# State-space drives with u stationary, E moving and the result transposed, and layer 1's imaginary E tables turned by VectorE

## The diff under test

The drives swap their operands: a block of `u4` (64 columns) is stationary and a block of E (128 columns) moves, and two blocks fill the two partition halves of one result. The result now has time chunks on the partitions, so ScalarE copies it from PSUM to `dlT` and TensorE transposes it back into PSUM, where VectorE's rotation reads it as before. In layer 1 VectorE turns the imaginary tables by 32x32 transposes straight from `Ei` into `ETi`, one quarter in each of the steps 6 to 9 of the preceding feed-forward block; TensorE's 16 transposes and the four copies of that layer go. The matmuls that spread the row scale move from behind unit 0 to inside it, the scale's diagonals on ScalarE between the halves of a split. ScalarE places 12 instead of 8 of the 16 pieces of the second half of u. VectorE's sequence changes: half of unit 2's split later, the second scaling ahead of the first rotation, the rotation back ahead of unit 4's split, the first evacuation of c ahead of the second rotation. The second turn of y moves inside unit 7.

```diff
--- before.py
+++ after.py
@@ -81,7 +81,7 @@
 TWO_PI_3 = 2 * math.pi - TWO_PI_1 - TWO_PI_2
 GELU_C = math.sqrt(2 / math.pi)
 
-UA = 8
+UA = (8, 12)
 DVE_LINKS = 6
 NPV = 13
 NBC = 5
@@ -93,6 +93,8 @@
 EA = (0, 2)
 STAT = (256, 0)
 TURNED = (2, 3, 7)
+EI_EARLY = (1,)
+EI_CHUNKS = (6, 7, 8, 9)
 
 
 def trunk(nc, x, p, ffn1_norm, ffn1_w_gate, ffn1_w_up, ffn1_w_down, mix_norm, w_in, conv_w, conv_b,
@@ -149,6 +151,7 @@
         zq = ps[:, 0:2, :].rearrange("p h (i c s) -> p h i c s", i=2, s=T)
         diag = bufA[:, 1024:1280].rearrange("p (t n) -> p t n", t=NT)
         rsb2 = tg[:, 0, 0:SEQ]
+        dlT = bufA[:, 0:1024]
         sqy = bufA[:, 0:1024].rearrange("p (i n) -> p i n", i=NCH)
         t1 = bufA[:, 0:1024]
         cy = bufA[:, 1024:2048].rearrange("p (i n) -> p i n", i=NCH)
@@ -214,11 +217,12 @@
         ct_ps, ct_done, pt_ps, pth_done = sem("ct_ps"), sem("ct_done"), sem("pt_ps"), sem("pth_done")
         ptl_done, hgb_done = sem("ptl_done"), sem("hgb_done")
         ssm_ready, et_ps, et_done = sem("ssm_ready"), sem("et_ps"), sem("et_done")
-        etd_done = sem("etd_done")
+        etd_done, eti_done = sem("etd_done"), sem("eti_done")
         kt_ps, kt_done = sem("kt_ps"), sem("kt_done")
         kc_ps, kc_done, kc_full, taps_done = sem("kc_ps"), sem("kc_done"), sem("kc_full"), sem("taps_done")
         rsx_done, ems_done, z_out, u4a_done, u4d_done = (
             sem("rsx_done"), sem("ems_done"), sem("z_out"), sem("u4a_done"), sem("u4d_done"))
+        du_ps, dle_done = sem("du_ps"), sem("dle_done")
         diag_done, rsb_ps, rsb_done, us_done = sem("diag_done"), sem("rsb_ps"), sem("rsb_done"), sem("us_done")
         c_out, cv_done = sem("c_out"), sem("cv_done")
         dl_ps, rot_in, scan_done, rot_out, s_done, y_ps = (
@@ -249,6 +253,14 @@
         def used(l, n):
 
             return l * UNITS + n + 1 + SLOTS
+
+        def placed_act(l, h):
+
+            return l * sum(UA) + sum(UA[:h + 1])
+
+        def placed_dve(l, h):
+
+            return 32 * l + 16 * (h + 1) - placed_act(l, h)
 
         def y_at(k, i):
 
@@ -484,13 +496,16 @@
                 act.wait_ge(kc_ps, l + 1)
                 nc.scalar.activation(kcf, ps[:, 1, :], ACT.Copy).then_inc(kc_done, 1)
                 E_turned(l, 0, 2)
-                split_at(l, U_IN + 2)
-                for t in range(NT):
-                    act.wait_ge(rsx_done, l * 2 + (t + 1))
-                    nc.scalar.activation(diag[:, t, :], ident[:], ACT.Copy, scale=rs[:, t:t + 1]).then_inc(diag_done, 1)
+                def diagonals():
+                    for t in range(NT):
+                        act.wait_ge(rsx_done, l * 2 + (t + 1))
+                        nc.scalar.activation(diag[:, t, :], ident[:], ACT.Copy, scale=rs[:, t:t + 1]).then_inc(diag_done, 1)
+
+                split_at(l, U_IN + 2, diagonals)
                 act.wait_ge(rsb_ps, l + 1)
                 nc.scalar.activation(rsb[:], ps[:, 4, 0:SEQ], ACT.Copy).then_inc(rsb_done, 1)
-                E_turned(l, 1, 0)
+                if l not in EI_EARLY:
+                    E_turned(l, 1, 0)
 
             def E_turned(l, r, b):
 
@@ -607,10 +622,18 @@
                 def drive_in(h):
 
                     act.wait_ge(us_done, l * 2 + (h + 1))
-                    for n in range(UA):
+                    for n in range(UA[h]):
                         s, q = n % 4, n // 4
                         nc.scalar.activation(u4q[32 * s:32 * s + 32, 2 * h:2 * h + 2, q, :], zq[32 * q:32 * q + 32, h, :, :, s],
                                              ACT.Copy).then_inc(u4a_done, 1)
+
+                def drive_evac(h):
+
+                    act.wait_ge(du_ps, l * 2 + (h + 1))
+                    if h == 1:
+                        act.wait_ge(dl_ps, l * 2 + 1)
+                    for n in range(2):
+                        nc.scalar.activation(dlT[:, 512 * n:512 * n + 512], ps[:, 2 + 2 * n + h, :], ACT.Copy).then_inc(dle_done, 1)
 
                 def place_taps(k):
 
@@ -647,16 +670,19 @@
                     nc.scalar.activation(dst, zgT[:, 2 * h:2 * h + 2, :], ACT.Copy).then_inc(zgh_done, 1)
 
                 drive_in(0)
-                E_turned(l, 1, 2)
+                if l not in EI_EARLY:
+                    E_turned(l, 1, 2)
                 act.wait_ge(ul_done, l * 16 + 8)
                 act.wait_ge(rsb_done, l * 2 + 1)
                 nc.scalar.activation(rsb2, rsb[:], ACT.Square).then_inc(rsb_done, 1)
                 split_at(l, U_IN + 3)
+                drive_evac(0)
                 act.wait_ge(kc_full, l + 1)
                 place_taps(0)
                 drive_in(1)
                 split_at(l, U_IN + 4)
                 place_taps(1)
+                drive_evac(1)
                 place_taps(2)
                 place_taps(3)
                 act.wait_ge(pvt_done, l + 1)
@@ -847,7 +873,7 @@
                 split_at(l, U_IN + 1)
                 E_turned(l, 0, 1)
                 E_turned(l, 0, 3)
-                split_at(l, U_IN + 2)
+                half_split(l, U_IN + 2, (U_IN + 2) % SLOTS, 0)
 
             def E_turned(l, r, b):
 
@@ -870,6 +896,14 @@
                 dve.wait_ge(hh_done, l * (2 * NFC + 2) + i + (f * (NFC + 1) + 1))
                 src = hidden_ps() if isinstance(i, int) and i == 0 else hTf[:]
                 nc.vector.tensor_tensor(hTL[:], src, hTH[:].bitcast(F32), ALU.subtract).then_inc(hl_done, 1)
+
+            def turn_Ei(l, s):
+
+                if s == 0:
+                    dve.wait_ge(ssm_ready, l * 2 + 2)
+                for a in range(4):
+                    last = nc.vector.transpose(ETi[32 * s:32 * s + 32, :, 32 * a:32 * a + 32], Ei[32 * a:32 * a + 32, :, s, :])
+                last.then_inc(eti_done, 1)
 
             def turn_blocks(l, f, i):
 
@@ -911,8 +945,13 @@
                             params_L()
 
                 step(1, params=f == 0)
-                with dve.Fori(2, NFC - 1) as i:
+                early = f == 0 and l in EI_EARLY
+                with dve.Fori(2, EI_CHUNKS[0] if early else NFC - 1) as i:
                     step(i)
+                if early:
+                    for s, i in enumerate(EI_CHUNKS):
+                        step(i)
+                        turn_Ei(l, s)
                 step(NFC - 1, turned=False)
                 for t in range(NT):
                     dve.wait_ge(hh_done, l * (2 * NFC + 2) + (f * (NFC + 1) + NFC + t))
@@ -940,7 +979,7 @@
             def drive_in(l, h):
 
                 dve.wait_ge(us_done, l * 2 + (h + 1))
-                for n in range(UA, 16):
+                for n in range(UA[h], 16):
                     s, q = n % 4, n // 4
                     nc.vector.tensor_copy(u4q[32 * s:32 * s + 32, 2 * h:2 * h + 2, q, :],
                                           zq[32 * q:32 * q + 32, h, :, :, s]).then_inc(u4d_done, 1)
@@ -1050,18 +1089,21 @@
                                             ALU.subtract).then_inc(zgl_done, 1)
 
                 scaled_u(l, 0)
-                E_turned(l, 1, 1)
+                if l not in EI_EARLY:
+                    E_turned(l, 1, 1)
                 drive_in(l, 0)
-                E_turned(l, 1, 3)
+                if l not in EI_EARLY:
+                    E_turned(l, 1, 3)
+                half_split(l, U_IN + 2, (U_IN + 2) % SLOTS, 1)
                 split_at(l, U_IN + 3)
+                scaled_u(l, 1)
                 rotate_in(l, 0)
-                scaled_u(l, 1)
                 drive_in(l, 1)
                 scan(l, 0)
+                rotate_out(l, 0)
                 split_at(l, U_IN + 4)
-                rotate_out(l, 0)
+                c_evac(l, 0)
                 rotate_in(l, 1)
-                c_evac(l, 0)
                 v_evac(l, 0)
                 split_at(l, U_IN + 5)
                 scan(l, 1)
@@ -1408,7 +1450,7 @@
                 pool.wait_ge(kc_done, l + 1)
                 g.tensor_tensor(kc[96:128], kc[96:128], dtmp[96:128], ALU.add).then_inc(kc_full, 1)
                 pool.wait_ge(kc_full, l + 1)
-                pool.wait_ge(et_ps, l * 8 + 8)
+                pool.wait_ge(et_ps, l * 8 + (4 if l in EI_EARLY else 8))
                 for state in (Sr, Si):
                     g.memset(state[:, :, 0:1], 0.0).then_inc(s0_done, 1)
                 for k in range(2):
@@ -1665,13 +1707,13 @@
                 down(l, f, i - 1, n, n % SLOTS, say_t0=down_t0, between=lambda: turn_hidden(l, f, i))
                 last_down(l, f)
 
-            def w_in_unit(l, j, between=None):
+            def w_in_unit(l, j, beside={}):
 
                 n = U_IN + j
                 take(l, n)
                 if j in (2, 3):
-                    pe.wait_ge(u4a_done, l * (2 * UA) + UA * (j - 1))
-                    pe.wait_ge(u4d_done, l * (2 * (16 - UA)) + (16 - UA) * (j - 1))
+                    pe.wait_ge(u4a_done, placed_act(l, j - 2))
+                    pe.wait_ge(u4d_done, placed_dve(l, j - 2))
                 elif j in (4, 6):
                     pe.wait_ge(c_out, l * 2 + (j // 2 - 1))
```

(49 more changed lines are left out.)

## What the kernel has to compute

```python
for i in range(DEPTH):                      # DEPTH = 2, SEQ = 256, D_MODEL = 1024
    h = h + 0.5 * swiglu(rmsnorm(h, ffn1_norm[i]), ffn1_w_gate[i], ffn1_w_up[i], ffn1_w_down[i])
    z = rmsnorm(h, mix_norm[i]) @ w_in[i]
    ...                                     # z_b, z_c, z_v, z_s are column ranges of z
    y_a = short_conv_group(z_b, z_c, z_v, conv_w[i], conv_b[i])
    y_s = s5_group(z_s, ...)
    ...
# s5_group: 32 groups of 16 channels, each with 64 complex states
bu_re = jnp.einsum("blgh,gph->blgp", u, bb_re)      # the drive
bu_im = jnp.einsum("blgh,gph->blgp", u, bb_im)
...
_, _, h_re, h_im = lax.associative_scan(combine, (a_re, a_im, bu_re, bu_im), axis=1)
y = (jnp.einsum("blgp,ghp->blgh", h_re, C_re) - jnp.einsum("blgp,ghp->blgh", h_im, C_im) + D * u)
```

## Where the time went without the edit

| | |
|---|---|
| time, median of 3 runs | 1009.96 us (1009.95 to 1010.05) |
| profiled execution, its own time | 1009.84 us |
| span of the profile | 1008.0 us |
| TensorE matmul busy | 993.0 us (99%) |
| TensorE weight load busy | 843.2 us (84%) |
| VectorE busy | 832.2 us (83%) |
| ScalarE busy | 508.7 us (50%) |
| GpSimd busy | 372.3 us (37%) |
| granted TensorE clock, mean | 0.998 |
| chain that ended last | TensorE 94%, VectorE 3% |

### Profiler output for the unedited kernel

How to read it: one execution, slowest core, us unless ns; L and a number is a source line. 1 busy time by engine, 2 the same in 40 slices (tenths; PEclk the granted TensorE clock), 3 DMA queues, 4 the chain that set the end, 5 groups by cost and what they waited for, 6 DMA issues and landing times.

```text
span 1008.0 us, 15432 instructions
## 1 busy us (share of the span) xinstructions
PE 993.0 (99%) x5233; PEld 843.2 (84%) x5233; DVE 832.2 (83%) x1336; ACT 508.7 (50%) x702; POOL 372.3 (37%) x579
## 2 busy tenths in 40 slices
PE   8999999999999999999999999999999999999996
PEld 6888878899988888888878888888998788888885
DVE  5788999899877788996779977877998688787865
ACT  5544344474755444444555444445656454444453
POOL 6888999810137888980008600001002000000001
PEclk9999999999999999999999999999999999999999
DMA  9665555532557846564636556463334664646541
GB/s 285 202 225 198 177 170 204 167 126 106 186 165 182 271 144 217 163 237 169 209 125 205 185 194 211 164 237 112 111 127 168 202 210 147 232 163 212 193 162 42
DMA packets 143419, 181.56 MB, mean 180 GB/s; under 512 B 18384, under 2 KB 125584, under 8 KB 143376
## 3 DMA queue, kind: packets, MB, share of 16 engines
q1 hardware_dynamic: 143088, 180.48, 53.8%
q10 hardware_dynamic: 288, 0.52, 0.1%
HBM read 179.93 MB, written 1.05 MB: 180 GB/s over the span
## 4 chain that ended last, share of the span: by engine, by line
PE 94%; DVE 3%; issue 1%; ACT 1%; POOL 0%; POOLq 0%; ACTq 0%; DVEq 0%
PE ps L1461 30%; PE ps L1463 29%; PE ps L1462 29%; PE ps L1476 1%; DVE wL L788 1%; PE ps L1752 1%; DVE hTf L879 1%; PE ps L1735 1%; PE ps L1736 1%; PE ps L1705 1%; PE ps L1603 0%; PE ps L1582 0%; ACT wH L429 0%; DVE xres L829 0%; PE ps L1862 0%
## 5 line engine op out<-in xcount | busy, mean ns | idle before, releaser
L788 DVE TENSOR_TENSOR wL<-raw,wH 128x1024 fp32r<-128x1024 f32 x336 | 427.0, 1315 | 29.6 <-ACT wH L429 28.3
L429 ACT ACTIVATE wH<-raw 128x1024 fp32r<-128x1024 f32 x336 | 335.8, 1050 | 88.7 <-PE ps L1463 84.9
L1461 PE MATMUL ps<-wH,uH 128*128 128x512 f32 x832 | 326.4, 392 | 4.1 <-DVE wL L788 2.9
L1463 PE MATMUL ps<-wH,uL 128*128 128x512 f32 x832 | 324.0, 389 | 0.0
L1462 PE MATMUL ps<-wL,uH 128*128 128x512 f32 x832 | 323.9, 389 | 0.0
L1461 PEld LDWEIGHTS ps<-wH,uH 128*128 128x128 f32 x832 | 156.2, 188 | 38.4 <-DVE uL L815 3.2
L1463 PEld LDWEIGHTS ps<-wH,uL 128*128 128x128 f32 x832 | 156.2, 188 | 32.8
L1462 PEld LDWEIGHTS ps<-wL,uH 128*128 128x128 f32 x832 | 156.3, 188 | 31.3
L879 DVE STREAM_TRANSPOSE hTf<-bufB 32x128 f32<-32x128 f32 x576 | 174.5, 303 | 8.6
L1461 PE MATMUL ps<-wH,hTH 128*128 128x512 f32 x352 | 138.0, 392 | 0.0
L1463 PE MATMUL ps<-wH,hTL 128*128 128x512 f32 x352 | 137.1, 390 | 0.0
(11 more groups left out here) (190 smaller groups left out, 1088.0 us busy)
## 6 DMA issues: line engine op xcount, KB each, us to landing
raw<-in_ffn_w_down_dram SPq DMA_DIRECT2D x88, 512.0 KB, 4.1
raw<-in_ffn_w_gate_dram SPq DMA_DIRECT2D x86, 512.0 KB, 4.0
raw<-in_ffn_w_up_dram SPq DMA_DIRECT2D x86, 512.0 KB, 5.0
raw<-in_w_in_dram SPq DMA_DIRECT2D x32, 512.0 KB, 4.3
raw<-in_w_out_dram SPq DMA_DIRECT2D x16, 512.0 KB, 4.0
raw<-in_ple_w_gate_dram SPq DMA_DIRECT2D x16, 512.0 KB, 3.9
raw<-in_glu_w_dram SPq DMA_DIRECT2D x4, 512.0 KB, 3.8
raw<-in_ple_w_proj_dram SPq DMA_DIRECT2D x4, 512.0 KB, 3.7
```

The lines of the kernel that those rows point to most:

```text
L429: nc.scalar.activation(wH[:, slot, w], raw[:, slot, w], ACT.Copy).then_inc(wh_done, 1)
L788: nc.vector.tensor_tensor(wL[:, slot, w], raw[:, slot, w], wH[:, slot, w].bitcast(F32), ALU.subtract).then_inc((wl_half, wl_done)[a], 1)
L1461: mul(o, sH, vH, start=start, stop=False)
L1463: return mul(o, sL, vH, start=False, stop=stop)
```

## Measured

The kernel needs nearly the same time, 0.14% less.

The changed kernel takes 1008.48 us (median of 22 runs, 1008.11 to 1008.96) against 1009.96 us (22 runs, 1009.64 to 1010.52): 1.48 us less, ratio 0.9986 with a 95% interval of 0.998 to 0.9992. That is faster beyond the noise, by 0.15%. The profiled execution took 1008.45 us, its span is 1006.7 us.

A forecast was written before the change was run, and what follows sets the result against it. The prediction took TensorE to bound the kernel, with a small lead over VectorE around layer 1's mixer. It summed 1009.96 - 5.1 (TensorE's saving) + 1.2 (new wait in layer 1) = 1006.1 us, range 1004.2 to 1008.6.

The forecast's parts named there:

- TensorE's saving of 5.1 us: TensorE's unbroken sequence: four drives give back 6.9 us, their transposes add 3.5, layer 1's dropped transposes save 1.75.
- the 1.2 us held back by VectorE: Layer 1's mixer: a new wait of about 1.2 us, as TensorE arrives 3.5 us earlier, VectorE about 2; layer 0 none.
- room of 0.6 us: Layer 1: the second gate product starts at 760.26 us, some 0.6 us ahead of the gate matmuls needing it.
- The prediction's own worst case: Feed-forward lag and late drive results in both mixers become TensorE waits, 4.4 and about 3 us against 5.1: 1012.3 us.
- The pace of the drive: New drives on TensorE run like the output products, 0.058 us a record: 32 records take 1.85 us, against 3.57 us.
- 4.1 us for a chunk: Early turning on VectorE: about 1.0 us per block of 512, against 3.0 us free in a feed-forward step.
- let the weight buffers take up the lag: VectorE falls 1.1 us behind in each of four feed-forward steps; three weight slots should absorb most of 4.4 us.

## Afterwards

### Why the prediction was right in direction and too high in gain

The forecast was 1006.1 us (1004.2 to 1008.6), with 0.78 on faster. The time of 1008.48 us lies just inside the slow edge of that range, and the gain is 1.48 us where 3.9 us were forecast. That it lies inside at all is owed to the width of the range: of the two terms of its sum, TensorE's saving of 5.1 us came out as 4.3 us, and the 1.2 us held back by VectorE as 2.8 us.

**The main cause.** The mixer's end is set by VectorE. It goes from its first rotation of a drive's result to the second gate product (the last product of the convolution group) in a fixed time, with no wait for TensorE between. TensorE's GLU unit, which follows the eight units of the mixer and writes where that product reads, waits for it. In layer 0 that product did not start earlier (265.96 us against 265.79 us before), and nothing was gained; in layer 1 it started 1.44 us earlier (758.82 against 760.26 us), and the kernel gained 1.48 us. TensorE reached the GLU units 1.36 and 2.98 us earlier than before and gave back 1.23 us of waits in each, and 0.17 us more in the two steps just behind the waits, which leaves 1.5 us. The cause was tested from VectorE's side: with four more of its copies in each mixer moved to ScalarE the kernel took 1006.37 us, 2.1 us less, and the waits were gone but for one step of 0.31 us in each mixer.

**The step that missed: VectorE holds back 1.2 us in layer 1 and nothing in layer 0.** It held back 1.23 us in both. The 1.2 us for layer 1 agrees with this by luck: the prediction's own figures, TensorE 3.5 us earlier, VectorE about 2 us and room of 0.6 us, leave 0.9 us, and each of the three was off (2.98, 1.44 and 0.24 us). The prediction counted what left VectorE's sequence (it did become 2.0 us shorter, 48.8 to 46.8 us) and forgot what moved its start. The old rotation read the drive's result as soon as the drive, in the middle of unit 1, had ended. The new one needs the result turned back, and the transposes stand behind the second half of unit 1. In layer 0 the rotation so starts 2.18 us later than before, which eats the 2.0 us; in layer 1 the 16 missing transposes (1.75 us) bring it back to 0.56 us later, and that is the difference of the layers. (The sum is 0.13 us short because layer 1's mixer itself began 0.09 us later than before and layer 0's 0.04 us earlier.) With the early turning left out of the change the kernel took 1009.95 us, as before. With the swapped drives alone it took 1014.0 us, because the sequence then kept its 48.8 us and started 2.1 us late. The prediction's own worst case had named late drive results, and priced them at 3 us; the timeline before already showed that VectorE has no wait for TensorE there that could take up a late start (its only wait there, 1.70 us, is for ScalarE's work behind VectorE's own results and moves along).

**Mis-sized on TensorE: the sum of -5.1 us.** Reached at the GLU units were -4.3 us. The pace of the drive was right: the prediction took 1.85 us for the 32 records of a drive (two for each of its 16 matmuls) from the output products' pace, and they took 1.90 us, against 3.57 us. What it left out are the borders, where the array goes over to half-width tiles and back. The step into the new drive takes 0.21 us and the step out of it 0.20 us, and the first step behind it 0.22 us, where a step inside the units takes 0.12 us. With its borders the new drive costs 2.09 us, and the old ones 3.68 and 3.57 us, so two swapped drives give back 3.07 us in a mixer and not 3.44 us: 0.37 us less in each mixer, 0.7 us in all, which is the gap to within 0.1 us. The other pieces that the change sets into a unit cost nothing at their borders: 8 transposes take 0.87 us wherever they stand, and the turn of y takes 0.44 us for each half inside a unit, 0.87 us before in one piece.

The Trainium skill, "TensorEngine Tiling (Array Packing)", section "Key Properties", says that tiles of the array run independently, so that loads and matmuls of different tiles go side by side. The trace fits that, with 0.059 us for a record of 64 stationary columns in alternating halves and 0.112 us for one of the old form, though the two forms also differ in shape and no run here separates the two. The same section says that a change of the tiling mode drains the engine. The long steps at the borders of the new drive (0.21, 0.20 and 0.22 us against 0.12 us) are in keeping with that.

**The early turning costs nothing, but not for the reason forecast.** The prediction gave VectorE 4.1 us for a chunk (a quarter of the imaginary tables) against 3.0 us free in a feed-forward step, and let the weight buffers take up the lag. There is no lag: the chunk takes 2.85 us, 0.71 us for a block of 512 columns and not 1.0 us. The rows before gave 0.316 us for a block of 128 columns, which times four would be 1.26 us; the prediction had taken a part of that off as fixed without saying how much, and too little. The Trainium skill, "VectorE: DVE Perf Modes", section "The TRN2 errata — SBUF-src ops pay a fixed extra latency per instruction", says that VectorE operations with their source in SBUF are slow by a fixed time for each instruction and not by a factor; the two sizes here agree (from 0.316 to 0.71 us for four times the columns). The chunk just fits: VectorE is busy for 15.64 of 16 us, TensorE for all 16.

**The parts do not add.** The swapped drives cost 4.1 us alone and are worth 2.5 us inside the change (with the old drives put back the kernel took 1010.96 us). The early turning saved 0.6 us alone by its median, within the noise of that comparison, and 1.5 us inside the change. Alone it ran into the placing of u, which still waited for the row scale behind unit 0: TensorE waited 1.04 us for it. The changed sequence does the second scaling in the time in which VectorE would only wait for the transposes: 0.6 us, which with the four copies moved to ScalarE (1.27 us) is nearly all of the 2.0 us that made room for the new drives. What each of these two moves is worth by itself no run shows.

### What to carry to other kernels

An engine that is busy for 99% of the span may still not set the time of a stage: look for the other engine that runs there without waiting for the first, take its start (what releases its first instruction) and its length apart, and price a change by how it moves each. A faster operation whose result arrives by a longer way is a loss when a consumer with no spare time starts with it; here that was 2.1 us later in each mixer for 0.6 to 0.7 us saved per drive on TensorE. Give the consumer other work for that time, as the second scaling did, and take work out of its sequence, as the move of copies to ScalarE did. Placing the transposes closer behind the drive would bring the start forward too; no run here tried it. And price a piece from the last start ahead of it to the second start behind it, in a row where it stands: its own duration leaves the borders out.

### What the runs showed of the hardware that I had not expected

VectorE's sequence of 70 instructions, its one wait for ScalarE included, repeats its length to 0.01 us across layers and kernels (48.81, 48.80, 48.81 us), so a shift of its start can be read off its end to that precision. And changes between kinds of matmul on TensorE do not all have a price. A drive of half-width tiles costs 0.21 us to step into, 0.20 us to step out of and 0.22 us for the first step behind it, where 0.12 us is usual. Behind transposes the first step of a unit is long too, 0.20 us, but the step ahead of it, from the last transpose, is 0.03 us where transposes are 0.11 us apart, so that nothing is lost: 4 transposes take 0.44 us inside a unit and 8 take 0.87 us. A single long step is no price; the sum over both steps is.
